# Four tiles of a projection from the scaled input, and modulation products in another order

### What is the reference?

```python
x = x + gate[:, None] * out_x                     # yb: second half of ev_w_out's product
hx = modulate(rmsnorm(x, g), shift, scale)        # h * (1 + scale) + shift
p = hx @ po["w_in"]                               # columns 0..2047: ou, 2048..4095: og
...                                               # windows of 2, 4, 8, 16 over ou, less ou -> d
...                                               # d @ w_grp (grp), times scale and silu(og) -> y
x = x + gate[:, None] * (y @ po["w_out"])         # oa, ob
```

### What does the change do?

Tiles 0 to 3 of ou are computed from `x * sc1` (split into `xa_hi` and `xa_lo` chunk by chunk as yb's tiles end), without the root. Two more columns of the moving operand hold `shift1`, so column 256 of the result is the shift's share of each output feature. VectorE then multiplies the result by the inverse root (`ou_root`), and ScalarE adds the shift's share on its way into `opad`. Tiles 4 to 15 use the normalised input as before. The fillers between yb and ou are gone, and the statistics matmuls run after ou 0. Modulation pairs 0 and 1 go from the ou stage to the yb stage, each later one a place forward; pair 13 goes from og to grp; group 7 goes from yb to the end of grp, and `MOD_ORDER` loads it after groups 8 to 11.

```diff
-MOD_ORDER = list(range(MOD_TILES // MOD_SLOTS))
+MOD_ORDER = [0, 1, 2, 3, 4, 5, 6, 8, 9, 10, 11, 7] + list(range(12, MOD_TILES // MOD_SLOTS))
...
-                if g == 9:
+                if g == 8:
                     pool.wait_ge(tile_done, TILE[("ou", 6)] + 1)
...
-                elif g == 10:
+                elif g == 9:
                     add_up([(sqx[:, 0, :], sqx)], sq_ready, KT, KT - 1)
...
-            keep_busy(4)
-            two_chunks(px[0], sq1, 1, KT)
-            keep_busy(14)
             h1 = (lambda k: h1_hi[:, k, :], lambda k: h1_lo[:, k, :])
-            side_by_side([("ou", t) for t in range(4)], *h1, (h_ready, 0))
+            for t in range(4):
+                thirds("ou", t, lambda k: xa_hi[:, k, :], lambda k: xa_lo[:, k, :], TS1, (xa_ready, 1) if t == 0 else None)
+                if t == 0:
+                    two_chunks(px[0], sq1, 1, KT)
             for t in range(4, 2 * KT):
-                thirds("ou", t, *h1)
+                thirds("ou", t, *h1, ready=(h_ready, 0) if t == 4 else None)
...
             root_table()
+            act.activation(xa_hi[:, :, T:TS1], shift1.rearrange("p (k a) -> p k a", a=1).to_broadcast([P, KT, 2]), ACT.Copy) \
+               .then_inc(xa_rounded, 1)
             for t in range(KT):
                 done("yb", t)
+                emptied(act, "yb", t)
+                act.activation(xa_hi[:, t, 0:T], x[:, t, :], ACT.Identity, scale=sc1[:, t:t + 1]).then_inc(xa_rounded, 1)
                 squares("yb", t, sq1)
+            highs("ou", 4)
 
             root_of_mean(5, vr1[:], px[0])
             shifted(0, h1_hi, t1, shift1)
+            highs("ou", 6)
             act.wait_ge(pads_ready, 1)
-            highs("ou", 5)
-            for t in range(2 * KT):
-                if t < 4:
-                    act.wait_ge(tile_done, TILE[("ou", t)] + 1)
-                else:
-                    done("ou", t)
+            for t in range(4):
+                emptied(act, "ou", t)
+                act.activation(opad[:, t, :, 8:8 + GRID_W], first1[:, t, :].rearrange("p (r c) -> p r c", c=GRID_W),
+                               ACT.Identity, bias=sums1[:, t:t + 1]).then_inc(first_ou, 1)
+            for t in range(4, 2 * KT):
+                done("ou", t)
...
             for t in range(KT):
+                if t == 4:
+                    lows("yb", 4)
+                    second_pair(0, dump_y)
+                    lows("yb", 5)
+                    second_pair(1, dump_y)
                 add_to_x("yb", t, gate0)
-                if t < 4:
-                    mod_tiles(7, 1, t, 1)
+                if t < KT - 1:
+                    ahead("yb", t, 4 if t < 4 else 2)
+                emptied(v, "yb", t)
+                v.wait_ge(xa_rounded, t + 2)
+                v.scalar_tensor_tensor(out=xa_lo[:, t, 0:T], in0=x[:, t, :], scalar=sc1[:, t:t + 1],
+                                       in1=xa_hi[:, t, 0:T].bitcast(F32), op0=ALU.mult, op1=ALU.subtract).then_inc(xa_ready, 1)
...
             lows("ou", 3)
+            rstd(4, vr1[:], vr1[:])
+
+            def ou_root(t):
+
+                v.wait_ge(tile_done, TILE[("ou", t)] + 1)
+                S.do(v.tensor_copy(sums1[:, t:t + 1], psum_of("ou", t)[:, T:T + 1]))
+                S.sync()
+                v.tensor_tensor(first1[:, t, :], psum_of("ou", t)[:, 0:T], vr1[:], ALU.mult).then_inc(free_of("ou", t), 1)
+
+            ou_root(0)
+            modulate(0, x, vr1[:], sc1, shift1, t1, h1_hi, h1_lo, range(4))
+            lows("ou", 4)
+            modulate(0, x, vr1[:], sc1, shift1, t1, h1_hi, h1_lo, range(4, KT + 2))
+            ou_root(1)
+            lows("ou", 5)
+            ou_root(2)
+            ou_root(3)
             S.do(v.memset(opad[:, :, :, 0:8], 0.0))
             v.memset(opad[:, :, :, 8 + GRID_W:PW], 0.0).then_inc(pads_ready, 1)
-            rstd(4, vr1[:], vr1[:])
-            modulate(0, x, vr1[:], sc1, shift1, t1, h1_hi, h1_lo)
+            lows("ou", 6)
             v.wait_ge(pads_ready, 1)
...
-            second_pair(0)
-            second_pair(1)
-            lows("ou", 5)
+            lows("ou", 7)
             second_pair(2)
+            lows("ou", 8)
             pooled(0)
-            lows("ou", 7)
+            lows("ou", 9)
             second_pair(3)
-            lows("ou", 9)
+            lows("ou", 11)
             pooled(1)
-            lows("ou", 11)
-            second_pair(4)
             lows("ou", 14)
             pooled(2)
             lows("og", 2)
             pooled(3)
-            pairs_after = {1: 5, 2: 6, 4: 7, 5: 8, 7: 9, 8: 10, 10: 11, 11: 12, 14: 13}
+            pairs_after = {1: 4, 2: 5, 4: 6, 5: 7, 7: 8, 8: 9, 10: 10, 11: 11, 14: 12}
...
-                if t in (1, 4):
-                    second_pair(14 + t // 4)
+                if t in (1, 3, 5):
+                    second_pair(13 + t // 2)
+                if t >= KT - 1:
+                    mod_tiles(7, 1, 2 * (t - KT + 1), 2)
```

More of the change, by code:

```diff
@@ L232, in build @@
         dump = at("dump", W + 8, [D])
+        dump_y = at("dump_y", W + 56, [D])
         PW = GRID_W + 16
@@ L240, in build @@
         vr1 = at("vr1", W + 94, [T])
+        TS1 = T + 2
+        xa_hi, xa_lo = at("xa_hi", W + 77.75, [KT, TS1], F32R), at("xa_lo", W + 85.875, [KT, TS1], F32R)
+        first1 = at("first1", W + 12, [4, T])
         h1_hi = at("h1_hi", W + 97.25, [KT, T], F32R)
@@ L364, in build @@
         xg_ready = sem("xg_ready")
+        xa_rounded, xa_ready, first_ou = sem("xa_rounded"), sem("xa_ready"), sem("first_ou")
         modA = columns(2 * KT).rearrange("p (k w) -> p k w", w=2)
@@ L377, in build @@
         sc1, gate1 = columns(KT), columns(KT)
+        sums1 = columns(4)
         shift1 = columns(KT)
@@ L1387, in tt_, with modulate @@
                 return v.tensor_tensor(o, a, b, op)
-            def modulate(count, src, rstd, scale, shift, tmp, hi, lo):
-                for s in range(KT + 2):
+            def modulate(count, src, rstd, scale, shift, tmp, hi, lo, steps=range(KT + 2)):
+                for s in steps:
                     if s < KT:
@@ L1691, in add_to_x @@
             def add_to_x(name, t, gate):
-                if t < KT - 1 or name == "ob":
+                if name != "yb" and (t < KT - 1 or name == "ob"):
                     ahead(name, t)
@@ L1698, in add_to_x, with second_mods, second_pair @@
                                        in1=xt, op0=ALU.mult, op1=ALU.add).then_inc(free_of(name, t), 1)
-            for t in range(KT):
-                add_to_x("yb", t, gate0)
-                if t < 4:
-                    mod_tiles(7, 1, t, 1)
+            def second_mods(g, s, row, dst, t, last, aside):
+                v.wait_ge(modw_in[s], 16 * (MOD_AT[g] + 1))
+                S.sync()
+                out_ = modw[s][:] if last else aside[:]
+                a = v.scalar_tensor_tensor(out=out_, in0=modw[s][:], scalar=1.0, in1=c_row[:, row, :], op0=ALU.mult,
+                                           op1=ALU.mult, accum_out=dst[:, t:t + 1])
+                if last:
+                    a.then_inc(modw_used[s], 1)
+                else:
+                    S.do(a)
+            def second_pair(n, aside=dump):
+                g, s = 8 + n // MOD_SLOTS, n % MOD_SLOTS
+                t = g * MOD_SLOTS + s
+                second_mods(g, s, 2, mod_c, t - 4 * KT, False, aside)
+                second_mods(g, s, 0, mod, t, True, aside)
+            v.wait_ge(crow_ready, 3)
+            v.wait_ge(xa_rounded, 1)
+            v.tensor_tensor(xa_lo[:, :, T:TS1], shift1.rearrange("p (k a) -> p k a", a=1).to_broadcast([P, KT, 2]),
+                            xa_hi[:, :, T:TS1].bitcast(F32), ALU.subtract).then_inc(xa_ready, 1)
+            for t in range(KT):
+                if t == 4:
[3 more added lines that the diff above has]
+                    second_pair(1, dump_y)
+                add_to_x("yb", t, gate0)
+                if t < KT - 1:
[4 more added lines that the diff above has]
+                                       in1=xa_hi[:, t, 0:T].bitcast(F32), op0=ALU.mult, op1=ALU.subtract).then_inc(xa_ready, 1)
             def rstd(n, t, dst):
@@ L1737, in inner @@
                 return opad[:, 4 * g:4 * g + 4, :, 8:8 + GRID_W].rearrange("p a r c -> p (a r) c")
[L1739 to L1751, removed]
-            v.wait_ge(in_con2, 16)
[L1754 to L1759, removed]
+            v.wait_ge(in_con2, 16)
             def pooled(g):
+                if g == 0:
+                    v.wait_ge(first_ou, 4)
                 for t in range(4 * g, 4 * g + 4):
```

### Where does the old version spend its time?

One profiled execution on the slowest core, in us unless ns is written; L12 is line 12 of the kernel. 1 busy time (PEld: TensorE's weight loads), 2 busy tenths in 40 slices (PEclk: granted clock), 3 DMA queues, 4 the chain that ended last, 5 costly groups with the idle time before them and its releaser, 6 DMA issues.

```text
span 908.5 us, 17445 instructions
## 1 busy us (share of the span) xinstructions
PE 889.2 (98%) x7172; PEld 834.4 (92%) x7172; DVE 700.0 (77%) x1008; ACT 500.7 (55%) x718; POOL 142.5 (16%) x254
## 2 busy tenths in 40 slices
PE   8999999999999999999999999999999999999996
PEld 7788776689999999989999999999999999999995
DVE  5689667989897999978579975797985688656553
ACT  5384888897744455325554474574444444444441
POOL 0003874800021002300211100300001000000000
PEclk9999999999999999999999999999999999999999
DMA  9946987885675777866628844555565386666661
GB/s 365 385 142 219 310 266 227 271 281 178 210 275 198 254 266 262 292 216 190 183 84 319 283 139 140 192 153 180 172 183 171 123 267 209 183 182 178 202 202 54
DMA packets 55294, 195.44 MB, mean 215 GB/s; under 512 B 7856, under 2 KB 7984, under 8 KB 53808
## 3 DMA queue, kind: packets, MB, share of 16 engines
q1 hardware_dynamic: 39600, 147.73, 50.6%
q0 software_dynamic: 15616, 46.61, 14.9%
HBM read 188.60 MB, written 1.05 MB: 209 GB/s over the span
## 4 chain that ended last, share of the span: by engine, by line
PE 76%; DVE 11%; ACT 5%; DMA 4%; issue 3%; SPq 0%; DVEq 0%; ACTq 0%
PE ps L575 22%; PE ps L577 21%; PE ps L576 21%; PE ps L736 3%; DVE w_lo L1373 3%; DMA raw<-in_stream 2%; PE px L654 2%; DMA m<-in_mod_w 2%; PE ps L665 2%; ACT w_hi L958 1%; DVE win L1387 1%; PE px L841 1%; DVE dump L1744 1%; PE px L816 1%; ACT la L1078 1%
## 5 line engine op out<-in xcount | busy, mean ns | idle before, releaser
L1373 DVE TENSOR_TENSOR w_lo<-raw,w_hi 128x1024 fp32r<-128x1024 f32 x232 | 280.5, 1226 | 103.7 <-ACT w_hi L958 103.1
L958 ACT ACTIVATE w_hi<-raw 128x1024 fp32r<-128x1024 f32 x232 | 243.2, 1056 | 116.1 <-DMA raw<-in_stream 116.0
L575 PE MATMUL ps<-h_hi,w_hi 128*128 128x256 f32 (+1 forms) x928 | 273.9, 295 | 7.1 <-DVE w_lo L1373 2.8
L576 PE MATMUL ps<-h_lo,w_hi 128*128 128x256 f32 (+1 forms) x928 | 269.5, 290 | 0.0
L577 PE MATMUL ps<-h_hi,w_lo 128*128 128x256 f32 (+1 forms) x928 | 269.3, 290 | 0.0
L575 PEld LDWEIGHTS ps<-h_hi,w_hi 128*128 128x128 f32 x928 | 177.6, 191 | 17.6 <-issue 6.4
L576 PEld LDWEIGHTS ps<-h_lo,w_hi 128*128 128x128 f32 x928 | 177.7, 191 | 3.6 <-issue 1.2
L577 PEld LDWEIGHTS ps<-h_hi,w_lo 128*128 128x128 f32 x928 | 177.7, 191 | 2.6
L452 POOL DMA_DIRECT2D modw<-in_mod_w x80 | 42.8, 537 | 384.7 <-DVE modw L1407 242.7
L575 PE MATMUL ps<-h2o_hi,w_hi 128*128 128x256 f32 x352 | 101.5, 288 | 0.0
L577 PE MATMUL ps<-h2o_hi,w_lo 128*128 128x256 f32 x352 | 99.6, 283 | 0.0
(11 more groups left out here) (336 smaller groups left out, 1759.5 us busy)
## 6 DMA issues: line engine op xcount, KB each, us to landing
raw<-in_stream SPq DMA_DIRECT2D x252, 512.0 KB, 4.0
modw<-in_mod_w POOLq DMA_DIRECT2D x80, 512.0 KB, 5.8
m<-in_mod_w SPq DMA_DIRECT2D x8, 1024.0 KB, 19.4
shifts<-upad POOLq DMA_DIRECT2D x128, 35.5 KB, 4.9
c_row<-in_c_rows SPq DMA_DIRECT2D x3, 512.0 KB, 6.3
ctxT<-in_ctxT SPq DMA_DIRECT2D x1, 1024.0 KB, 5.2
x<-in_xT SPq DMA_DIRECT2D x1, 1024.0 KB, 7.2
ctx2T<-in_ctx2T SPq DMA_DIRECT2D x1, 1024.0 KB, 6.6
```

The source lines that it names most:

```text
L575: pe.matmul(o, wh, hi, start=start, stop=False)
L576: pe.matmul(o, wh, lo, start=False, stop=False)
L958: act.activation(w_hi[split[0] % HI_RING][:], raw[n % RING][:], ACT.Copy).then_inc(w_hi_ready, 1)
L1373: v.tensor_tensor(w_lo[n % RING][:], raw[n % RING][:], w_hi[split[0] % HI_RING][:].bitcast(F32), ALU.subtract).then_inc(w_lo_ready, 1)
```

### How fast was the old version?

| what | value |
|---|---|
| median of 3 runs | 911.57 us (909.45 to 919.23) |
| the profiled execution's own time | 910.26 us |
| its span in the trace | 908.5 us |
| TensorE busy | 889.2 us (98%) |
| VectorE busy | 700.0 us (77%) |
| ScalarE busy | 500.7 us (55%) |
| GpSimd busy | 142.5 us (16%) |
| DMA | 195.44 MB, 215 GB/s |

### What did the forecast say?

TensorE and VectorE were taken as balanced in the 52 us after yb. 5.4 us gained less 4 to 5 given back leaves some 1 us off 910.3: 909.0 us, 8 times in 10 between 905.0 and 912.5.

### Faster or slower?

The kernel now needs 0.56% more time.

| | before | changed |
|---|---|---|
| median | 910.92 us (909.45 to 919.23, 20 runs) | 916.16 us (914.87 to 920.25, 20 runs) |
| span of the profiled execution | 908.5 us | 914.6 us |
| TensorE, VectorE busy | 889.2, 700.0 us | 889.7, 707.8 us |

The ratio to the kernel before is 1.0056, with a 95% interval of 1.0044 to 1.0069. The change costs 5.2 us. A second timing of the changed kernel, on another chip, gave 915.58 us against 911.54 us (1.0041, 1.0017 to 1.0064).

What follows compares the result with a forecast made beforehand.

Steps and rivals of the forecast that it cites:

- Between yb and ou: TensorE's 6.3 us gap from yb to ou shrinks to the statistics; ou's first four tiles end about 5.4 us earlier.
- The gain given back in ou and og: After yb, ou tiles 5, 6, 9, 10 and 12 wait 1 to 2 us each for w_lo; 4 to 5 us given back.
- nothing would be freed on VectorE: After yb, VectorE loses 5.0 us of pairs but gains w_lo 2.4, low part 0.4 and scaled copies about 3 us.
- The last pooled group: Its start, at 336.58 after a wait for ou's last tile, stays there or comes up to 1.5 us earlier.
- Behind grp: The weight group moved behind grp falls where VectorE has slack; no cost in us was given for it.
- The other side that was named: In ou, ScalarE writes opad before rounding tile 7's weights; VectorE slides, losing the gain and about 2 us more: 913 us.

### Why was the prediction wrong?

**The main cause.** Four modulation products of one weight group, 4.6 us of VectorE, now run between the last products of grp and the weights of ob. The rounded-off part (w_lo) of the weights of ob 2 came 3.7 us later than before, while TensorE was 1.6 us earlier, and TensorE stood still for 4.2 us and then ran at half clock for some microseconds. With only those four products left out, the changed kernel took 910.96 us against 910.95 us before; with only that group moved and nothing else changed, the kernel before took 916.1 us, as much as the changed kernel's 916.16.

**Between yb and ou: right.** It was said that the 6.3 us gap would shrink to the statistics and the first tiles end 5.4 us earlier. ou is under way at 281.69 instead of 288.02, with 0.7 us of statistics behind its first tile, so 5.6 us were gained.

**The gain given back in ou and og: right in the main.** It was said that VectorE had no spare time there, that ou 5, 6, 9, 10 and 12 would wait 1 to 2 us each for w_lo, about 6 us in all, and that 4 to 5 us would be given back and some 1 us be left. VectorE was busy 48.99 of 52 us there. TensorE's listed waits for w_lo between yb and grp were 6 and 3.7 us in all (3 and 1.6 us before). Four of the five tiles named were among them (5, 9, 10 and 12, with 0.4 to 1.0 us each). Counted from one matmul's start to the next, with the delays too short for the list, TensorE lost 6.8 us from 281 to 385 against 2.8 before, so 4.0 us were given back, and grp started 1.6 us earlier. That nothing would be freed on VectorE was a little off: the four scaled copies out of PSUM took 2.2 us instead of about 3, and a third pair, passed on from og to grp, wasn't counted. VectorE was busy 95.6 us from 282 to 384 against 98.0 before. The last pooled group began 1.6 us earlier, where up to 1.5 was said.

**Behind grp: wrong, and this step failed.** The prediction put it as "the group moved behind grp falls where VectorE has slack". Through grp that is so: before, VectorE was busy 19.5 of the 28 us from 384 to 412, and half of its idle time was waiting for TensorE. But the products weren't put there. They went to the end of grp, and from 412 to 428 VectorE was busy 14.2 of 16 us before the change: the last parts of y, three w_lo, the scale columns, the context's normalised input (16 operations of 0.4 us), and then w_lo of ob 2, in a fixed order. It finished that one at 427.9 for a TensorE that wanted it at about 429.1. A block of 4.6 us, which made it 3.7 us later, met a margin of 1.2 us. The margin was also shrunk from the other side: what the early start gained brought TensorE there 1.6 us sooner.

**The price of the wait.** Nothing was forecast for it. The wait was 4.2 us long, and behind it TensorE's granted clock was 0.50, with matmuls 0.21 us apart instead of 0.12. The Trainium skill, "TensorE: Matmul & The Clock Gate", section "Wait — 56ns, not 53.3ns?", gives a start-to-start time of N / 1.2 GHz for the lower clock; for 256 columns that is an estimate of 0.213 us, and the trace agrees with 0.21. Filler matmuls in the wait kept the clock up, and the median was 1.0 us lower (915.58 to 914.62 us on one chip, a difference not clear of noise). With them the kernel was still 3.1 us slower than before, so most of the loss is the wait itself. The sum for the profiled execution: 4.2 us of waiting, 2.5 us by the clock and 0.8 us in front of the next statistics, less the 1.6 us that it was ahead, make 5.9 us; its span was 6.1 us longer. In another trace of the same kernel the clock cost 1.6 us and the wait before the statistics was missing, which makes about 4.2 us. The medians are 5.2 us apart, in between.

**The other side that was named** was a slower kernel through a late w_hi for ou 7 in the ou stage, with 913 us. The delay was there: VectorE sat idle 1.75 us in front of that tile's w_lo at 303.39, until ScalarE, which wrote the four tiles of opad first, had rounded it. grp was 1.6 us early all the same. The slower outcome came by another way, at a place that the prediction had called free.

**Would another place have paid?** With the group back in the yb stage, beside the two pairs that the change had put there, the kernel took 914.7 us: the wait at ob 2 shrank to 0.49 us, and yb ended 3.3 us later. And with the group's products gone altogether it was only as fast as before (910.96 us): the wait at ob 2 still took 0.5 us and one before the next statistics 0.9 us, nearly all of a lead of 1.6. No run here shows a gain from the early start in the whole kernel's time.

### What carries over to other kernels?

Slack is a place in an engine's order, not a share of a stage. Before work is moved, find the next thing behind that place that the bottleneck engine takes from this engine, and compare two times, when it is ready and when it is wanted. The gap between them is the room (1.2 us here), and a gain made upstream shrinks it. The Trainium skill says in "Perfetto Trace Analysis", section "Optimization Strategy", that kernels can have several regimes and that gaps are to be looked for within the one of interest. Here VectorE was 70% busy in grp and 89% busy in the 16 us behind it, and the work went to the border of the two.

Where two engines are balanced, an earlier start of one can be paid back within the stage: of 5.6 us gained here, 1.6 us reached the next stage.

### What did the runs show of the hardware?

TensorE's granted clock fell from 1.00 to 0.50 around each of three long waits. In one trace of the changed kernel (a wait of 4.2 us) it fell before TensorE resumed at 431.72 (0.67 from 430, 0.50 from 431), and in another trace of it (also 4.2 us) about when TensorE resumed at 431.24 (1.00 from 430, 0.81 from 431, 0.50 from 432). Behind the wait of 3.17 us, in the kernel before with only the one weight group moved, it fell more than 1 us after TensorE had resumed. It didn't fall in the 0.5 us waits, nor with fillers in the wait. How long it stayed low differed from execution to execution of the same kernel: in one trace of the changed kernel the stretch from 433 to 436 was granted 0.50 and that from 436 to 439 0.81, in the other 0.66 and 1.00. That makes 0.9 of the 1.6 us between them from the start of grp to the second block's own tokens (95.2 and 93.6 us); the other part is a wait of 0.8 us before the statistics, which only the first one has.

In one execution of the kernel with fillers the convolution stage, far ahead of any change, ended 7.6 us later than in the changed kernel's trace (last matmul of the shifted copies at 199.6 instead of 192.0). Its own time was 920.8 us, with a median of 915.14 us. So part of what lies between a kernel's lowest and highest time can come from stages that the change doesn't touch; the cause of this delay stays open.
